# Attention steps issued in pairs on TensorE in a hybrid RG-LRU and attention encoder layer

## The edit

TensorE's loop goes over the steps by two: the scores of steps k and k+1, then the bias of both, then the other work of both (eight matmuls of a v tile, or four of an out-projection tile), then the values of both. The semaphore that releases the exponential of a step is raised after its last matmul, in step order. The programs of the other engines are as before.

```diff
-            near = min(256 - d0, n)
             for x in range(2):
                 pr = slice(x * 64, (x + 1) * 64)
-                mm = h.matmul(bank(sb + x, n), ks[pr, c, kb * 128:(kb + 1) * 128], qs[pr, c, q0:q0 + n], start=True, stop=near <= 0)
-            if near > 0:
-                for x in range(2):
-                    mm = h.matmul(bank(sb + x, near), ident_bf[:], Etab[:, 2 * c + x, d0:d0 + near], start=False, stop=True)
-            mm.then_inc(sem["at_s"], 1)
+                mm = h.matmul(bank(sb + x, n), ks[pr, c, kb * 128:(kb + 1) * 128], qs[pr, c, q0:q0 + n], start=True, stop=near(k) <= 0)
+            return mm
...
+        def bias(k):
+            c, d0, sb = STEPS[k][1], geom(k)[7], geom(k)[8]
+            for x in range(2):
+                mm = h.matmul(bank(sb + x, near(k)), ident_bf[:], Etab[:, 2 * c + x, d0:d0 + near(k)], start=False, stop=True)
+            return mm
+
+        def scores2(k):
+
+            m0 = scores(k)
+            if near(k) <= 0:
+                m0.then_inc(sem["at_s"], 1)
+            m1 = scores(k + 1)
+            if near(k) <= 0 and near(k + 1) <= 0:
+                m1.then_inc(sem["at_s"], 1)
+            if near(k) > 0:
+                bias(k).then_inc(sem["at_s"], 1 if near(k + 1) > 0 else 2)
+            if near(k + 1) > 0:
+                bias(k + 1).then_inc(sem["at_s"], 1)
...
-        for k in range(CH0 + 96):
+        for k in range(0, CH0 + 96, 2):
             if k < NP:
-                scores(k)
+                scores2(k)
             if k < 2 * (80 - VA0):
-                ip_part(VA0 + k // 2, k % 2 * 4, k % 2 * 4 + 4)
+                ip_part(VA0 + k // 2, 0, 8)
             if CH0 <= k < CH0 + 96:
                 o, q = (k - CH0) // 4, (k - CH0) % 4
-                out_part(o, 2 * q, 2 * q + 2)
-            for v in VALUES_AT.get(k, []):
+                out_part(o, 2 * q, 2 * q + 4)
+            for v in VALUES_AT.get(k, []) + VALUES_AT.get(k + 1, []):
                 values(v)
             for t in range(2):
-                if k == ST_STEP(t):
+                if k + 1 == ST_STEP(t):
                     stats2(t)
```

More of the change, by code:

```diff
@@ L600, in scores, with near @@
             q0 = qt * 512 + t0
-            near = min(256 - d0, n)
             for x in range(2):
                 pr = slice(x * 64, (x + 1) * 64)
-                mm = h.matmul(bank(sb + x, n), ks[pr, c, kb * 128:(kb + 1) * 128], qs[pr, c, q0:q0 + n], start=True, stop=near <= 0)
-            if near > 0:
-                for x in range(2):
-                    mm = h.matmul(bank(sb + x, near), ident_bf[:], Etab[:, 2 * c + x, d0:d0 + near], start=False, stop=True)
-            mm.then_inc(sem["at_s"], 1)
+                mm = h.matmul(bank(sb + x, n), ks[pr, c, kb * 128:(kb + 1) * 128], qs[pr, c, q0:q0 + n], start=True, stop=near(k) <= 0)
+            return mm
+        def near(k):
+            n, d0 = geom(k)[6:8]
+            return min(256 - d0, n)
+        def bias(k):
[14 more added lines that the diff above has]
+                bias(k + 1).then_inc(sem["at_s"], 1)
         def values(k):
```

## The program it belongs to

```python
kp = jnp.pad(k, pad); vp = jnp.pad(v, pad)          # 8 chunks of 64 frames of lookback
band_idx = jnp.arange(nc)[:, None] + jnp.arange(LOOKBACK + 1)[None, :]
rel = LOOKBACK * CHUNK + qi[:, None] - kj[None, :]
bias = rel_bias[:, jnp.clip(rel, -REL_CLIP, REL_CLIP) + REL_CLIP]
s = jnp.einsum('bnqhd,bnkhd->bnhqk', q, kb).astype(jnp.float32) * scale
s = s + bias.astype(jnp.float32)[None, None]
s = jnp.where(valid[None, :, None, None, :], s, NEG_INF)
p = jax.nn.softmax(s, axis=-1).astype(v.dtype)
o = jnp.einsum('bnhqk,bnkhd->bnqhd', p, vb)
...
y = jnp.concatenate([y_rnn, y_att], axis=-1) @ w_out[l]
x = x + g1[:, None, :] * y
```

## Where the time went without the edit

| | before |
|---|---|
| time, median of 3 runs | 866.53 us (864.96 to 867.51) |
| time of the profiled execution | 866.77 us |
| its span on the slowest core | 864.7 us |
| PE (TensorE matmul) busy | 781.3 us (90%) |
| DVE (VectorE) busy | 521.4 us (60%) |
| ACT (ScalarE) busy | 426.2 us (49%) |
| POOL (GpSimd) busy | 254.3 us (29%) |
| scores matmuls (L604), x224 | 34.7 us, 306 ns mean |
| values matmuls (L625), x224 | 46.3 us, 299 ns mean |
| exponentials (L885), x112 | 77.2 us, 702 ns mean |

### Profiler output for the unedited kernel

One profiled execution on the slowest core, in us unless ns is written; L12 is line 12 of the kernel. 1 busy time (PEld: TensorE's weight loads), 2 busy tenths in 40 slices (PEclk: granted clock), 3 DMA queues, 4 the chain that ended last, 5 costly groups with the idle time before them and its releaser, 6 DMA issues.

```text
span 864.7 us, 11909 instructions; the slowest of 8 cores (860.5 to 864.7 us)
## 1 busy us (share of the span) xinstructions
PE 781.3 (90%) x4099; PEld 352.1 (41%) x4099; DVE 521.4 (60%) x617; ACT 426.2 (49%) x518; POOL 254.3 (29%) x193
## 2 busy tenths in 40 slices
PE   0338999997999999889999999999999999999993
PEld 0123445443444444334444444444444444444441
DVE  1537698666544487858777777777777721115233
ACT  1236459888677777457544545454554511112111
POOL 2002004332214454423445353544535250000001
PEclk9999999999999999989999999999999999999997
DMA  9998909976551103399533333444333099004632
GB/s 184 188 246 165 160 7 144 127 119 146 50 190 55 49 2 108 138 171 260 50 38 36 37 37 38 41 41 41 37 38 37 1 109 189 1 1 132 161 97 97
DMA packets 112185, 81.42 MB, mean 94 GB/s; under 512 B 71680, under 2 KB 91520, under 8 KB 112000
## 3 DMA queue, kind: packets, MB, share of 16 engines
q0 software_dynamic: 88608, 37.52, 37.6%
q1 hardware_dynamic: 23520, 43.15, 16.0%
HBM read 101.40 MB, written 16.78 MB: 137 GB/s over the span
## 4 chain that ended last, share of the span: by engine, by line
PE 72%; DMA 7%; ACT 7%; issue 5%; DVE 5%; POOL 2%; another core or an unknown queue 1%; DVEq 0%; ACTq 0%; POOLq 0%
PE psum L707 33%; PE psum L727 15%; PE psum L549 10%; DMA wring<-ada_w 7%; ACT pbuf L885 3%; PE psum L639 3%; PE psum L552 2%; PE psum L625 2%; PE psum L604 2%; PE psum L607 1%; DVE xn L990 1%; PE psum L661 1%; ACT h L901 1%; POOL wd L457 1%
## 5 line engine op out<-in xcount | busy, mean ns | idle before, releaser
L707 PE MATMUL psum<-h,uring 128*128 128x512 bf16 x1408 | 304.9, 379 | 2.5 <-ACT h L901 1.6
L707 PEld LDWEIGHTS psum<-h,uring 128*128 128x128 bf16 x1408 | 137.4, 98 | 169.7 <-issue 4.7
L727 PE MATMUL psum<-gbuf,wd 128*128 128x512 bf16 x704 | 156.8, 379 | 1.1 <-POOL gbuf L467 0.7
L549 PE MATMUL psum<-hy,wring 128*128 128x512 bf16 x512 | 116.9, 387 | 9.2 <-DMA wring<-w_in 8.0
L467 POOL TENSOR_TENSOR gbuf<-cg,cv 128x1024 bf16<-128x1024 f32 x44 | 103.9, 2363 | 21.0 <-DVE cv L1162 20.4
L727 PEld LDWEIGHTS psum<-gbuf,wd 128*128 128x128 bf16 x704 | 68.7, 98 | 84.6 <-issue 2.0
L934 ACT ACTIVATE cg<-psum,prm 128x1024 f32<-128x1024 f32 x44 | 52.9, 1203 | 92.0 <-PE psum L707 92.0
L885 ACT ACTIVATE pbuf<-psum 128x1024 bf16<-128x1024 f32 (+3 forms) x112 | 77.2, 702 | 38.6 <-PE psum L607 27.4
L1175 DVE SCALAR_TENSOR_TENSOR x2b<-psum,prm,x2b 128x512 f32<-128x512 f32 x32 | 23.7, 750 | 116.7 <-PE psum L727 116.7
L859 ACT ACTIVATE sq<-x2b 128x512 bf16<-128x512 f32 x32 | 20.1, 630 | 134.7 <-DVE x2b L1175 134.6
L454 POOL DMA_DIRECT2D uring<-w_up x44 | 39.7, 904 | 152.5 <-PE psum L707 152.5
(11 more groups left out here) (107 smaller groups left out, 834.2 us busy)
## 6 DMA issues: line engine op xcount, KB each, us to landing
wring<-ada_w POOLq DMA_DIRECT2D x12, 1024.0 KB, 12.8
uring<-w_up POOLq DMA_DIRECT2D x44, 256.0 KB, 4.5
xn<-xT SPq DMA_DIRECT2D x8, 1024.0 KB, 16.3
xb<-xT SPq DMA_DIRECT2D x8, 1024.0 KB, 11.0
x2d<-xb SPq DMA_DIRECT2D x8, 1024.0 KB, 9.8
x2b<-x2d SPq DMA_DIRECT2D x8, 1024.0 KB, 12.2
outT<-x2b SPq DMA_DIRECT2D x32, 256.0 KB, 3.3
wd<-w_down POOLq DMA_DIRECT2D x8, 704.0 KB, 22.4
```

What stands on the lines that cost most here:

```text
L549: mm = h.matmul(bank(ip_bank(i)), w[:, kc, mc * 128:(mc + 1) * 128], hy[:, kc, cols(t)], start=kc == 0, stop=kc == 7)
L707: mm = h.matmul(bank(b), uring[n % NU][:, kc, :], h2[:, kc, cols(t)], start=kc == 0, stop=kc == 7)
L727: mm = h.matmul(bank(d % 4), wd[m][:, kc, :], gbuf[kc][:, cols(t)], start=kc == 0, stop=kc == NFC - 1)
```

## Timing with the edit

Run time stayed within half a per cent, up by 0.24%.

The changed kernel took 868.25 us (866.43 us the fastest of 12 runs); the kernel before, timed beside it, 866.04 us. The ratio is 1.0024 (95% interval 1.0014 to 1.0034), about 2.1 us slower. Medians include a few disturbed runs; the ratios leave them out. The profiled execution took 868.41 us, with a span of 866.2 us on its slowest core.

A forecast was written before the change was run, and what follows sets the result against it. The prediction took TensorE to bound attention, with ScalarE close behind. A loss of 0 to 2 us over 12 groups and a gain of about 2 us beside v tiles summed to near zero: 866.0 us, between 859.5 and 872.0.

The forecast's parts named there:

- Leaving the half-row matmuls and coming back: TensorE, attention: about 0.11 us lost each way; halving the switches frees 12 us over 56 pairs, 0.84 us per eight steps.
- Little of it reaches the end: First half of a group: second scores wait for ScalarE's exponential just before; some 9.9 us for a group.
- The two waits: Second scores of a group's first pairs wait for ScalarE: next scores start near 3.0 us, TensorE goes on near 6.3.
- A group took 9.7 to 10.0 us before: Groups of eight steps: some 9.9 us against 9.7 to 10.0 before, so 12 groups are 0 to 2 us slower.
- the sum: Whole kernel: 0 to 2 us lost over 12 groups, about 2 us saved beside v tiles; total near zero.
- The 20 steps with v tiles save about 2 us: Steps beside v tiles: TensorE work hides ScalarE, so 10 pairs times 0.21 us save about 2 us.
- The strongest way to the slower side: Groups of eight: waits and VectorE's corner masks cost 0.5 us more in each of 12, ending at 872 us.
- Near zero, with a slight lean to faster: Whole kernel: 866.0 us; chances 0.35 faster by over 0.3%, 0.35 within 0.3%, 0.30 slower.
- both terms: Attention: 12 groups 0 to 2 us slower, and the 20 steps beside v tiles about 2 us faster.

## Review

### Why the prediction was wrong

Attention runs in 112 steps. The first 20 stand beside the matmuls of v tiles; from step 22 on they stand beside the output projection, most of them in groups of eight (one block of 512 queries, two heads).

The main cause of the outcome: issuing attention by two steps saves TensorE 0.21 us a pair, but a pair's second scores now wait for the second exponential of the pair before, so that ScalarE's logarithms, reciprocals and roots hold up TensorE. Its idle time before scores that waited for exponentials went from 1.6 to 14.0 us, and ten groups of eight steps from 97.74 to 100.32 us, which is the whole loss of 2.1 us and a little more. Pairing the later steps alone gave 869.69 us, ratio 1.0036 to the kernel before, and pairing the first 20 alone 865.37 us, ratio 0.9991, so the loss is in the groups of eight. That ScalarE's order makes it is shown by moving one operation: with the reciprocal of the denominators one place later on ScalarE, the changed kernel took 862.3 us and not 868.25, while the same move left the kernel before where it was (ratio 0.9994).

Point by point:

- *Leaving the half-row matmuls and coming back costs 0.21 us of TensorE, and the change halves that.* Right. Where TensorE bounds the work, beside the v tiles, four steps went from 6.70 to 6.27 us, 0.21 us a pair. The Trainium skill says, in "TensorEngine Tiling (Array Packing)", section Key Properties, that a change of tiling mode, not just of tile, drains TensorE. By that rule half-row matmuls of two steps behind each other should cost one drain and not two, and the trace agrees: four of them lose about 0.11 us once, on their way to the bias.
- *Little of it reaches the end, as the second scores of a pair wait for ScalarE in the first half of a group.* Right, in place and size: some 9.9 us for a group was forecast and 9.87 measured. The two waits were to end near 3.0 and 6.3 us behind the start of a group; the scores that waited started 2.90 and 6.18 us behind it.
- *A group took 9.7 to 10.0 us before, so that 12 groups lose 0 to 2 us.* This is the step that failed, by size: ten of these groups alone lost 2.6 us. The rows behind the forecast all lie between 332 and 342 us, late in attention, where VectorE also prepares the second norm. The four groups before that stage took 9.51 us each and lost 0.36 each, 1.4 us in all. Those of 9.9 us that follow no root lost nothing. They had spent 1.5 us in their seventh step, where the early groups spent 1.1; the trace lists there a wait of values for a corner mask of VectorE (1.3 us of such waits on the whole page of before, none on that of after). That this wait paid for the new one is read from the traces and was not isolated.
- *The reciprocal roots of the second norm (two operations of ScalarE, 1.2 us each time).* Missing from the sum, and a part of the same failed step. Each stands between the last two exponentials of a group, and the group behind it went from 9.90 to 10.48 us, 1.2 us for the two. With the 1.4 us above that makes the 2.6 us of the ten groups. With the root one exponential earlier these two groups took 9.92 us and the kernel 867.44 us, ratio 1.0007 and not 1.0024.
- *The 20 steps with v tiles save about 2 us.* Near on the cores that do not set the time, where the stretch from the first scores to the first out-projection matmul went from 37.5 to 35.9 us, and the second step that failed on those that do. On four of eight cores, the slowest among them, the stretch kept 37.4 us, since TensorE came out of its wait for the first exponentials with a granted clock of 0.50. That such a clock could take the gain back was in no term of the sum. With pairs beside the v tiles alone the kernel took 865.37 us, ratio 0.9991 (0.9981 to 1.0001), so about 0.8 us of gain is there, and at most 1.6.
- *The strongest way to the slower side: the waits and the corner masks behind them cost 0.5 us more in every group, 872 us.* Half of it came: the waits cost more than was put into the sum, but the masks were waited for less than before, and the time stayed well below 872 us.
- *Near zero, with a slight lean to faster (866.0 us).* The size was small, as forecast, and the sign was wrong: 868.25 us lies inside the range of 859.5 to 872.0, and within the 0.3% that had a chance of 0.35, but the interval of the ratio, 1.0014 to 1.0034, leaves no room for faster. The halves of the change show both terms off in the same direction: pairing the later steps cost 3.1 us where 0 to 2 were put in, and pairing the steps beside v tiles gave 0.8 us where 2 were.

### What to carry to other kernels

Batching two steps on the engine that is the bottleneck takes a step of slack out of the buffers between it and its partner; here there were two pairs of score banks, so one step was all the slack. Before a batch is made, walk the partner engine's list in order and look at what stands in front of each operation that the batch will wait for, also if that engine is busy for only half of the span. A rare operation, such as a root behind two of twelve groups, counts as well. Time the "before" of a repeated unit at several places: one group of eight here took 9.51, 9.90 or 10.07 us, and the forecast hung on which. If a batch ends in a wait, first try to move an operation that nobody is waiting for: one place later for one reciprocal turned +0.24% into -0.42%.

### What the runs showed of the hardware

Four half-row matmuls in a row, 512 and 384 wide, pass in 0.48 us with one loss of about 0.11 us where they go over to full-row matmuls, and none between the two pairs (their streaming is 0.37 us).

The granted clock of TensorE fell to 0.50 just as work came back after a wait of about 2 us, and this on 2 to 4 of 8 cores that run the same program, never on all. On other cores it was low earlier, where it cost no time in the end: on core 2 of the changed kernel it was 0.50 from 205 to 208 us, in the work ahead of that wait. In the three kernels that issue all steps beside the v tiles one by one, with a wait before the same scores, no core lost more than 0.3 us there in the profiled execution; four cores of the kernel before were at 0.50 in the first steps, ahead of the wait, and took 37.5 us to the first out-projection matmul like the others. Eight matmuls of 512 columns, most of them at 0.50, took 3.07 us; at 1.00 eight took 1.89 us. Issuing the first two steps alone did not mend it (868.02 us); what tells the cores apart was not found.
